# A hybrid decoder step on 8 cores: a whole-tile schedule for the sample layers, and the final norm's scaling on Pool

## Chip, cores and metric

The kernel runs on all 8 cores of one Trainium2 chip, each with its own sequences and no traffic between cores. The metric is device time in microseconds of the slowest core; less is better. The kernel before takes 755.24 us (median of 3 runs, 754.59 to 755.39).

## What is computed

One inference step of a two-layer decoder, for a group of new prompts (per core one sequence of 2048 tokens) and a group of decoding samples (per core 16 sequences of 4 tokens), with d_model 1024. Layer 0 is a gated recurrence, layer 1 a gated causal pooling; a final RMSNorm follows. The reference, cut:

```python
def recurrent_layer(x, conv_buf, h0, pos, g, w_in, conv_w, conv_b, w_r, b_r, w_i, b_i, lam, w_out):
    u = rmsnorm(x, g)
    xb, gate = jnp.split(u @ w_in, 2, axis=-1)
    xc, new_buf = causal_conv(xb, conv_buf, conv_w, conv_b)          # 4 taps
    hs, hT = rg_lru(xc, h0, pos, w_r, b_r, w_i, b_i, lam)             # h = a*h + b over time
    y = (hs.astype(x.dtype) * jax.nn.silu(gate)) @ w_out
    return x + y, new_buf, hT.astype(x.dtype)

def pool_layer(x, pool_buf, pos, g, w_in, w_grp, b_grp, scale, w_out):
    u = rmsnorm(x, g)
    xb, gate = jnp.split(u @ w_in, 2, axis=-1)
    ...                                # means over windows 2, 4, 8, 16, minus xb
    z = (jnp.einsum('btgi,gij->btgj', pooled, w_grp).reshape(B, T, D_POOL) + b_grp) * scale
    y = (z * jax.nn.silu(gate)) @ w_out
    return x + y, ext[:, -P:]
# y_prompt = rmsnorm(hp, final_norm); y_sample = rmsnorm(hs, final_norm)
```

The conv, recurrence and pooling states go in and out for the sample group and out for the prompt group.

## The kernel before

Work goes through five tiles in a row: four prompt tiles of 512 tokens (four subtiles of 128 rows), then one sample tile of 64 rows. All weights stay in SBUF in bf16. A tile passes layer 0, layer 1 and the final norm; the next tile's first norm is woven into the end of the one before.

Layer 0 and layer 1 treat the 1024 channels as 8 chunks of 128 partitions, two chunks at a time (`j` = 0 to 3). For a pair, `A1pe` projects it on PE (L463: 8 matmuls for each of four outputs), `A1evac` puts the carried state in front of the new columns in `EXT` (Pool copies the state in at L527, DVE or ACT evacuates PSUM behind it at L530 or L533, Pool copies the new state out at L536), `conv` makes four DVE instructions a chunk (L553, L557), `CASTRI` and `TANHV` cast, run the gate matmuls and tanh, `E0a` makes exponentials and logarithms on ACT (L594 to L603), `E0b` the recurrence: one scan a chunk for prompts (L619), eight small DVE instructions a chunk for the sample tile (L626, L629); Pool gates the result into `HG` (L634). Layer 1 has `P1` (pooling adds, L664, L671) and `Z1` (group matmuls, Identity on ACT at L697, gating on DVE at L700). `out_part1` (L481) multiplies the first six chunks with `W_out` before the last pair is done, `out_part2` (L496) the last two, and DVE adds to the residual in `XB` (L502).

A norm is `N1` (square with sum, Ln, Exp on ACT, L407 to L411), `N2` (scaling to bf16 on Pool, L419), `N3` (transposes on PE, L431) and `N4` (evacuation on DVE, L441). `final_norm` is `N1` and one DVE instruction in place (L510) per subtile; `store_y` and the next `load_x` stand on SP's queue behind it. At the very end `fm_to_rows` transposes the carried states on PE and copies them out of PSUM on DVE (L810), and 22 stores of states follow the 4 of `y_s` on SP's queue.

Order on every engine is the program's order of calls: a scheduler class (`Sched`) appends each instruction to its engine's list and makes it wait for the last writer and the readers of the buffers (`Buf`) that it names, on its own engine too. In program order the tile loop calls `out_part2` of layer 1, the next tile's first norm (`norm_pipeline`), `final_norm` of the four subtiles, `store_y`, and then layer 0 of the next tile.

Of the kernel before, what the change touches and what calls it, by code (L numbers as in the profile page):

```python
# [9 lines left out]
AF = mybir.ActivationFunctionType  # L10
ALU = mybir.AluOpType
# [3 lines left out]
NCH = 8  # L15
SEQ = 2048
T = 512
NSEQ_S = 16
STEPS = 4
TS = NSEQ_S * STEPS  # L20
EPS = 1e-6
POOL_W = (2, 4, 8, 16)
LN_HALF = float(np.log(0.5))

V_ANORM, V_CW0, V_CB, V_BR, V_BI, V_LAM, V_BNORM, V_BGRP, V_BSCALE = 0, 1, 5, 6, 7, 8, 9, 10, 11
# [26 lines left out]
class Sched:  # L52
# [46 lines left out]
    def run(self, eng, fn, reads=(), writes=(), deps=()):  # L99
        w = self._waits(eng, self._hazards(reads, writes, deps))  # L100
        key = "E_" + eng
        self.semcnt[key] += 1
        ev = Ev(key, self.semcnt[key])
        self.ops[eng].append((w, fn, key, 1))
        self._commit(ev, reads, writes)
        return ev
# [37 lines left out]
def build_program():  # L144
# [32 lines left out]
    with ExitStack() as es:  # L177
        S = Sched(nc, es)
# [4 lines left out]
        W_in = [sb("W_in0", [128, NCH, 2 * D], BF16), sb("W_in1", [128, NCH, 2 * D], BF16)]  # L183
        W_out = [sb("W_out0", [128, NCH, D], BF16), sb("W_out1", [128, NCH, D], BF16)]
        W_r = sb("W_r", [128, NCH, 128], BF16)
        W_i = sb("W_i", [128, NCH, 128], BF16)
        W_grp = sb("W_grp", [128, 8, 256], BF16)
        XBt = [sb("XB0", [128, 4, D], F32), sb("XB1", [128, 4, D], F32)]
        XSreg = sb("XSreg", [128, D], F32)
        UT = sb("UT", [128, NCH, T], BF16)  # L190
        HG = sb("HG", [128, NCH, T], BF16)
        EXTW = 15 + T + 1
        EXTt = [sb("EXT%d" % i, [128, EXTW], F32) for i in range(2)]
        TMP = sb("TMP", [128, 4096], F32)
        TRt = [sb("TR%d" % i, [128, T], F32) for i in range(2)]
        XCBt = [sb("XCB%d" % i, [128, T], BF16) for i in range(2)]
        A2Mt = [sb("A2M%d" % i, [128, T], F32) for i in range(2)]
        Ht = [sb("H%d" % i, [128, T], F32) for i in range(2)]
        FN = sb("FN", [128, D], F32)
# [13 lines left out]
        H0s = sb("H0s", [128, NCH, 3 * NSEQ_S], F32)  # L213
        H1s = sb("H1s", [128, NCH, 15 * NSEQ_S], F32)
        HSTs = sb("HSTs", [128, NCH, NSEQ_S], F32)
# [12 lines left out]
        bEXT = [Buf("ext0"), Buf("ext1")]  # L228
# [50 lines left out]
        def vcol(c, r):  # L279
            return VT[:, c, r:r + 1]  # L280
# [206 lines left out]
        def out_part2(l, tl, s):  # L487
            b, np_ = tl.xb, tl.npart
            for half in range(2):
                psi = 2 * s + half  # L490
                k0 = 6 if psi < NACC[l] else 0

                def f(e, half=half, psi=psi, k0=k0):
                    last = None
                    for k in range(k0, NCH):
                        last = e.matmul(PS[psi][0:np_, :], lhsT=HG[:, k, s * 128:s * 128 + np_],  # L496
                                        rhs=W_out[l][:, k, half * 512:(half + 1) * 512],
                                        start=(k == 0), stop=(k == NCH - 1))
                    return last
                S.run("pe", f, reads=bHGc + bW_out[l], writes=[bPS[psi]])  # L500
                Xh = XBt[b][0:np_, s, half * 512:(half + 1) * 512]
                S.run("dve", lambda e, Xh=Xh, psi=psi: e.tensor_tensor(out=Xh, in0=PS[psi][0:np_, :], in1=Xh, op=ALU.add),  # L502
                      reads=[bPS[psi], bXB[b][s]], writes=[bXB[b][s]])

        def final_norm(tl, s):
            b, np_ = tl.xb, tl.npart
            N1(tl, s, ("fin", s))
            ssc, bSS = rstd_of[("fin", s)]
            X = XBt[b][0:np_, s, :]
            S.run("dve", lambda e: e.scalar_tensor_tensor(out=X, in0=X, scalar=ssc, in1=FN[0:np_, :], op0=ALU.mult,  # L510
                                                          op1=ALU.mult), reads=[bXB[b][s], bSS, bFN], writes=[bXB[b][s]])

        def A1pe(l, tl, j):
            cs = (2 * j, 2 * j + 1)
# [191 lines left out]
        def layer0(tl):  # L706
            A1pe(0, tl, 0)
            A1evac(0, tl, 0)
            A1silu(0, tl, 0)
            CASTRI(tl, 0)  # L710
            TANHV(tl, 0)
            A1pe(0, tl, 1)
            for j in range(4):
                if j + 1 <= 3:
                    A1evac(0, tl, j + 1)
                if j == 3:
                    out_part1(0, tl)
                E0a(tl, j)
                if j + 1 <= 3:
                    A1silu(0, tl, j + 1)  # L720
                    CASTRI(tl, j + 1)
                E0b(tl, j)
                if j + 1 <= 3:
                    TANHV(tl, j + 1)
                if j + 2 <= 3:
                    A1pe(0, tl, j + 2)

        def layer1(tl, next_tl):
            guard = []
            for bb in alias_bufs:  # L730
                guard.append(bb.w)
                guard.extend(bb.readers())
            A1pe(1, tl, 0)
            A1evac(1, tl, 0)
            A1silu(1, tl, 0)
            A1pe(1, tl, 1)
            S.wait_only("dve", guard)
            P1(tl, 0)
            for j in range(4):
                if j + 1 <= 3:  # L740
                    A1evac(1, tl, j + 1)
                    A1silu(1, tl, j + 1)
                    P1(tl, j + 1)
                if j == 3 and next_tl is not None:
                    for s in range(next_tl.nsub):
                        N1(next_tl, s, ("l0", s))
                    for s in range(min(2, next_tl.nsub)):
                        N2(next_tl, s, ("l0", s))
                if j == 3:
                    out_part1(1, tl)  # L750
                Z1(tl, j)
                if j + 2 <= 3:
                    A1pe(1, tl, j + 2)
            lastdve = Ev("E_dve", S.semcnt["E_dve"])
            for bb in alias_bufs:
                bb.add_read(lastdve)

        SRX = [XBt[1][:, i, :] for i in range(4)]
        for j in range(3):
            S.dma(lambda e, j=j: e.dma_start(out=SRX[0][j * 16:(j + 1) * 16, :], in_=st_conv[:, j, :]), "ld_sr",  # L760
# [15 lines left out]
        for ti, tl in enumerate(tiles):  # L776
            nxt = tiles[ti + 1] if ti + 1 < len(tiles) else None
            if nxt is not None and ti + 1 != 1:
                load_x(nxt)
            layer0(tl)  # L780
            while wq:
                maybe_casts()
            for s in range(tl.nsub):
                out_part2(0, tl, s)
            norm_pipeline(tl, "l1")
            if ti == 0:
                state_transposes()
                load_x(tiles[1])
            layer1(tl, nxt)
            for s in range(tl.nsub):  # L790
                out_part2(1, tl, s)
            if nxt is not None:
                ns = nxt.nsub
                norm_pipeline(nxt, "l0", n1_done=range(ns), n2_done=range(min(2, ns)))
            for s in range(tl.nsub):
                final_norm(tl, s)
            store_y(tl)
# [93 lines left out]
```

How the kernel before makes its waits and increments, by code:

```python
            def body(eng):  # L126
                for (w, fn, inc, amt) in self.ops[engname]:
                    for (s, v) in w:
                        eng.wait_ge(sems[s], v)
                    if fn is None:
                        continue
                    inst = fn(eng)
                    inst.then_inc(sems[inc], amt)
```

## Time and profile before

| | before |
|---|---|
| median of 3 runs | 755.24 us |
| the profiled execution | 753.84 us |
| its span, first to last instruction (core 6) | 752.1 us |
| spans of the 8 cores | 748.9 to 752.1 us |
| PE busy | 495.4 us, 66% |
| DVE busy | 468.3 us, 62% |
| ACT busy | 384.7 us, 51% |
| POOL busy | 165.3 us, 22% |
| chain that ended last, by engine | PE 37%, DVE 25%, ACT 17%, issue 14%, POOL 2% |

All times are read on the slowest core. Busy shares are means over the whole span; the "chain that ended last" is followed back from the last instruction to what released it, step by step, so its shares add up over engines. Each prompt tile takes about 154 us, the sample tile and the tail the last 100 us.

### The profile page before, as it was taken

The page shows a single profiled execution, that of the slowest core. Times are in us where ns is not written, and L with a number is a line of the kernel's source. Part 1 is how long each engine was busy: PE and PEld are TensorE (multiplying, and loading weights), DVE is VectorE, ACT ScalarE, POOL GpSimd, SP SyncE. Part 2 cuts the span into 40 slices and gives each one's busy share as a digit, 9 for nine tenths or more (in the row PEclk, how much of TensorE's full clock was granted, in tenths as well). Part 3 has the DMA queues.
Part 4 walks back from the last instruction along what each step waited for, and adds up shares of the span by engine and source line. Part 5 has one row for each costly group of instructions (what it writes and reads, how often), then busy time and mean ns, then how long its engine had stood idle before and what let it go on. Part 6 is the DMA issues. An engine that isn't in the chain of part 4 may idle for free.

```text
span 752.0 us, 9087 instructions; the slowest of 8 cores (748.9 to 752.1 us)
## 1 busy us (share of the span) xinstructions
PE 495.4 (66%) x2316; PEld 224.1 (30%) x2352; DVE 468.3 (62%) x758; ACT 384.7 (51%) x698; POOL 165.3 (22%) x307
## 2 busy tenths in 40 slices
PE   0566584978657578968556879767567697624452
PEld 0222233433322233423222334332223343222332
DVE  0668846582867763829688447386885565665345
ACT  1277742454377842453777534536874343467230
POOL 4213422120113232211023232110223221011310
PEclk9997786998977797989986879899877798955577
DMA  8999960300230000001500000003000000020004
GB/s 180 154 165 160 156 115 7 113 1 0 113 112 1 0 0 1 1 1 40 184 1 1 0 1 1 1 1 126 2 0 1 0 2 0 1 113 1 1 1 85
DMA packets 19512, 34.67 MB, mean 46 GB/s; under 512 B 3203, under 2 KB 12419, under 8 KB 19462
## 3 DMA queue, kind: packets, MB, share of 16 engines
q0 software_dynamic: 13552, 13.63, 13.1%
q1 hardware_dynamic: 5910, 20.46, 8.8%
q8 instruction: 20, 0.33, 0.2%
q14 instruction: 30, 0.25, 0.1%
HBM read 37.75 MB, written 9.97 MB: 63 GB/s over the span
## 4 chain that ended last, share of the span: by engine, by line
PE 37%; DVE 25%; ACT 17%; issue 14%; POOL 2%; DMA 2%; DVEq 1%; ACTq 0%; POOLq 0%; SPq 0%
PE PS L463 18%; PE PS L481 13%; DVE TMP L557 5%; ACT JUNK L407 4%; DVE H L619 4%; PE PS L496 3%; DVE XB L510 2%; DVE UT L441 2%; DVE EXT L530 2%; DVE TMP L616 2%; DVE TMP L553 2%; DMA XSreg<-vecs 2%; ACT A2M L594 1%; ACT L594 1%; ACT TR L603 1%
## 5 line engine op out<-in xcount | busy, mean ns | idle before, releaser
L463 PE MATMUL PS<-UT,W_in 128*128 128x512 bf16 (+1 forms) x1260 | 272.9, 382 | 17.4 <-DVE UT L441 14.2
L463 PEld LDWEIGHTS PS<-UT,W_in 128*128 128x128 bf16 x1280 | 122.4, 111 | 166.3 <-issue 70.2
L481 PE MATMUL PS<-W_out,HG 128*128 128x512 bf16 (+1 forms) x352 | 99.7, 449 | 35.4 <-ACT SS L411 12.7
L575 PE MATMUL PS<-XCB,W_r 128*128 128x512 bf16 (+1 forms) x40 | 17.7, 443 | 113.8 <-ACT XCB L565 68.6
L557 DVE SCALAR_TENSOR_TENSOR TMP<-EXT,VT,TMP 128x512 f32<-128x512 f32 (+1 forms) x120 | 78.9, 658 | 12.8
L407 ACT ACTIVATE JUNK<-XB 128x1024 uint8<-128x1024 f32 (+1 forms) x51 | 53.3, 1045 | 59.7 <-DVE XB L502 59.7
L481 PEld LDWEIGHTS PS<-W_out,HG 128*128 128x128 bf16 (+1 forms) x360 | 40.2, 114 | 95.9 <-issue 68.1
L419 POOL TENSOR_SCALAR XSreg<-XB,SS 128x1024 bf16<-128x1024 f32 (+1 forms) x34 | 38.4, 1133 | 135.9 <-ACT SS L411 52.9
L502 DVE TENSOR_TENSOR XB<-PS,XB 128x512 f32<-128x512 f32 (+1 forms) x68 | 45.0, 688 | 33.9 <-PE PS L496 30.5
L533 ACT ACTIVATE EXT<-PS 128x512 f32<-128x512 f32 (+1 forms) x40 | 20.9, 523 | 80.7 <-PE PS L463 60.4
L700 DVE TENSOR_TENSOR HG<-A2M,TMP 128x512 bf16<-128x512 f32 (+1 forms) x40 | 22.8, 595 | 59.5 <-ACT A2M L697 59.2
L545 ACT ACT_TABLE_LOAD x25 | 32.1, 1283 | 47.4 <-PE PS L463 47.1
L619 DVE TENSOR_TENSOR_SCAN H<-TR,HSTp,TMP 128x512 f32<-128x512 f32 x32 | 53.4, 1669 | 3.7 <-DVE TMP L616 1.0
L496 PE MATMUL PS<-W_out,HG 128*128 128x512 bf16 (+1 forms) x180 | 43.7, 395 | 14.6 <-DVE HG L700 10.7
L545 ACT ACTIVATE TMP<-PS 128x512 f32<-128x512 f32 (+1 forms) x80 | 38.9, 521 | 27.2 <-PE PS L463 25.7
L431 PE MATMUL PS<-IDENTB,XSreg 128*128 128x128 bf16 (+1 forms) x272 | 24.8, 249 | 40.5 <-DVE UT L441 9.9
L664 DVE TENSOR_TENSOR TMP<-EXT 128x512 f32<-128x512 f32 (+7 forms) x40 | 25.2, 629 | 42.1 <-ACT EXT L533 41.7
L578 ACT ACTIVATE TR<-PS,DER 128x512 f32<-128x512 f32 (+1 forms) x40 | 24.4, 610 | 45.4 <-DVE H L619 31.4
L441 DVE TENSOR_TENSOR UT<-PS,VT 128x1024 bf16<-128x1024 bf16 (+1 forms) x34 | 39.5, 1187 | 11.7 <-PE PS L431 11.4
L697 ACT ACTIVATE A2M<-PS,DER,VT 128x512 f32<-128x512 f32 (+1 forms) x40 | 25.9, 702 | 39.2 <-PE PS L692 39.2
L584 DVE SCALAR_TENSOR_TENSOR TMP<-TMP 128x512 f32<-128x512 f32 (+1 forms) x40 | 25.5, 638 | 30.0 <-ACT TMP L581 30.0
L634 POOL TENSOR_TENSOR HG<-H,TMP 128x512 bf16<-128x512 f32 (+1 forms) x40 | 43.5, 1087 | 0.0
(97 smaller groups left out, 606.6 us busy)
## 6 DMA issues: line engine op xcount, KB each, us to landing
XB<-x_p SPq DMA_DIRECT2D x4, 2048.0 KB, 9.4
y_p<-XB SPq DMA_DIRECT2D x4, 2048.0 KB, 7.2
W_in<-a_w_in POOLq DMA_DIRECT2D x4, 1024.0 KB, 31.5
W_in<-b_w_in POOLq DMA_DIRECT2D x4, 1024.0 KB, 25.9
W_out<-a_w_out POOLq DMA_DIRECT2D x2, 1024.0 KB, 52.5
W_out<-b_w_out POOLq DMA_DIRECT2D x2, 1024.0 KB, 27.6
XB<-st_pool SPq DMA_DIRECT2D x15, 64.0 KB, 5.8
o_pool_s<-TMP SPq DMA_DIRECT2D x15, 64.0 KB, 2.0
```

Source lines behind the costliest of these rows:

```text
L407: S.run("act", lambda e: e.activation(out=junk, in_=X, func=AF.Square, accum_out=ssc), reads=[bXB[b][s]], writes=[bJUNK, bSS])
L419: S.run(N2_ENG, lambda e: e.tensor_scalar(out=xs, in0=X, scalar1=ssc, scalar2=0.0, op0=ALU.mult, op1=ALU.add), reads=[bXB[b][s], bSS], wri ...
L441: S.run("dve", lambda e: e.tensor_tensor(out=UT[:, :, s * 128:s * 128 + np_], in0=tbv, in1=gbc, op=ALU.mult), reads=[bPS[tb], bVT], writes ...
L463: last = e.matmul(PS[psi][:, 0:Tt], lhsT=W_in[l][:, k, m * 128:(m + 1) * 128], rhs=UT[:, k, 0:Tt], start=(k == 0), stop=(k == NCH - 1))
L481: last = e.matmul(PS[psi][0:np_, :], lhsT=HG[:, k, s * 128:s * 128 + np_], rhs=W_out[l][:, k, half * 512:(half + 1) * 512], start=(k == 0) ...
L496: last = e.matmul(PS[psi][0:np_, :], lhsT=HG[:, k, s * 128:s * 128 + np_], rhs=W_out[l][:, k, half * 512:(half + 1) * 512], start=(k == 0) ...
L502: S.run("dve", lambda e, Xh=Xh, psi=psi: e.tensor_tensor(out=Xh, in0=PS[psi][0:np_, :], in1=Xh, op=ALU.add), reads=[bPS[psi], bXB[b][s]], ...
L545: S.run("act", lambda e, q=q, ci=ci: e.activation(out=SG[q][:, 0:Tt], in_=PS[3 + 2 * ci][:, 0:Tt], func=AF.Silu), reads=[bPS[3 + 2 * ci]], ...
L557: S.run("dve", lambda e, k=k: e.scalar_tensor_tensor(out=xc, in0=ext[:, k * St:k * St + Tt], scalar=vcol(c, V_CW0 + k), in1=xc, op0=ALU.mu ...
L619: S.run("dve", lambda e, h=h, a=a, bt=bt, c=c: e.tensor_tensor_scan(out=h, data0=a, data1=bt, initial=HST[:, c, 0:1], op0=ALU.mult, op1=AL ...
L634: S.run("pool", lambda e, h=h, c=c, q=q: e.tensor_tensor(out=HG[:, c, 0:Tt], in0=h, in1=SG[q][:, 0:Tt], op=ALU.mult), reads=[bH[ci], bSG[q ...
L697: S.run("act", lambda e, mi=mi, c=c, zt=zt: e.activation(out=zt, in_=PS[6 + mi][:, 0:Tt], func=AF.Identity, scale=vcol(c, V_BSCALE), bias= ...
```

## The change

`final_norm` no longer uses DVE: Pool scales the subtile in place by its rstd, and then multiplies it in place by the weight row `FN`, two instructions instead of one. This holds for all five tiles.

The sample tile no longer uses `layer0` and `layer1` but `sample_layers`, which treats all 8 chunks at once. Per layer it issues all 128 projection matmuls as one group into two PSUM banks, one copy of all states in, one evacuation, one Silu. In layer 0 the convolution keeps its 8 + 24 instructions (per chunk, since the coefficients differ by chunk), and so do the tanh (16) and the Exp with per-chunk scales (8 + 8); the cast, Ln, second Exp, the products and each recurrence step are single instructions over all chunks (512 or 128 columns). In layer 1 the pooling adds run per window group (two chunks), 14 instructions instead of 28; Identity stays per chunk. One tracking buffer stands for each whole tile, where each chunk of a pair had its own before. `out_part1` is not called for the sample tile; `out_part2` does all 8 contraction steps there (16 matmuls).

The diff, cut (the new layer 1 and the tail of `sample_layers`, which hands its events back to the old buffers, left out in part):

```diff
...
-                k0 = 6 if psi < NACC[l] else 0
+                k0 = 6 if (psi < NACC[l] and tl.opened) else 0
...
-            S.run("dve", lambda e: e.scalar_tensor_tensor(out=X, in0=X, scalar=ssc, in1=FN[0:np_, :], op0=ALU.mult,
-                                                          op1=ALU.mult), reads=[bXB[b][s], bSS, bFN], writes=[bXB[b][s]])
+            S.run("pool", lambda e: e.tensor_scalar(out=X, in0=X, scalar1=ssc, scalar2=0.0, op0=ALU.mult, op1=ALU.add),
+                  reads=[bXB[b][s], bSS], writes=[bXB[b][s]])
+            S.run("pool", lambda e: e.tensor_tensor(out=X, in0=X, in1=FN[0:np_, :], op=ALU.mult),
+                  reads=[bXB[b][s], bFN], writes=[bXB[b][s]])
...
+        def sample_layers(tl, which):
...
+            bs = {k: Buf("s_" + k) for k in ("ext", "sg", "v", "xc", "xcb", "tr", "m", "h", "pt0", "pt1", "zt", "pl")}
...
+                inproj_all(0)
+                run("pool", lambda e: e.tensor_copy(out=ext[:, :, 0:HL], in_=H0s[:, :, :]), reads=bH0[False], writes=[bs["ext"]])
+                run("dve", lambda e: e.tensor_copy(out=ext[:, :, HL:EW], in_=xbps), reads=[bPS[2]], writes=[bs["ext"]])
+                run("pool", lambda e: e.tensor_copy(out=H0s[:, :, :], in_=ext[:, :, Tt:EW]), reads=[bs["ext"]], writes=bH0[False])
+                run("act", lambda e: e.activation(out=sg, in_=gps, func=AF.Silu), reads=[bPS[3]], writes=[bs["sg"]])
+                for c in range(NCH):
+                    run("dve", lambda e, c=c: e.tensor_scalar(out=xc[:, c, :], in0=ext[:, c, 0:Tt], scalar1=vcol(c, V_CW0),
+                                                              scalar2=vcol(c, V_CB), op0=ALU.mult, op1=ALU.add),
+                        reads=[bs["ext"], bVT], writes=[bs["xc"]])
+                for k in range(1, 4):
+                    for c in range(NCH):
+                        run("dve", lambda e, c=c, k=k: e.scalar_tensor_tensor(
+                            out=xc[:, c, :], in0=ext[:, c, k * St:k * St + Tt], scalar=vcol(c, V_CW0 + k), in1=xc[:, c, :],
+                            op0=ALU.mult, op1=ALU.add), reads=[bs["ext"], bVT, bs["xc"]], writes=[bs["xc"]])
+                run("act", lambda e: e.activation(out=xcb, in_=xc, func=AF.Copy), reads=[bs["xc"]], writes=[bs["xcb"]])
...
+                for c in range(NCH):
+                    run("act", lambda e, c=c: e.activation(out=m[:, c, :], in_=tr[:, c, :], func=AF.Exp, scale=K2[:, c:c + 1],
+                                                           bias=K2[:, c:c + 1]), reads=[bs["tr"], bDER], writes=[bs["m"]])
+                run("act", lambda e: e.activation(out=m, in_=m, func=AF.Ln, scale=-1.0, bias=1.0), reads=[bs["m"]], writes=[bs["m"]])
...
+                for st in range(STEPS):
+                    sl = slice(st * St, (st + 1) * St)
+                    prev = HSTs[:, :, :] if st == 0 else h[:, :, (st - 1) * St:st * St]
+                    run("dve", lambda e, sl=sl, prev=prev: e.tensor_tensor(out=h[:, :, sl], in0=tr[:, :, sl], in1=prev, op=ALU.mult),
+                        reads=[bs["tr"], bs["h"]] + bHST[False], writes=[bs["h"]])
...
-            layer0(tl)
+            tl.opened = tl.prompt
+            if tl.prompt:
+                layer0(tl)
+            else:
+                sample_layers(tl, 0)
...
-            layer1(tl, nxt)
+            if tl.prompt:
+                layer1(tl, nxt)
+            else:
+                sample_layers(tl, 1)
...
```

## Rows read from the trace of the kernel before

**Rows 1.** The chain of waits near the third handover: start us, us, who, count.

```profile
503.21 3.42 DVE XB L510 x3
```

**Rows 2.** Timeline of that handover: start us, us, engine, line, form, count [idle before].

```profile
500.67 0.18 POOL L527 COPY EXT<-H0p 128x3 f32<-128x3 f32 x1
...
503.44 8.75 PE L463 MATMUL PS<-UT,W_in 128*128 128x512 bf16 x31 [1.55 <-DVE UT L441]
...
507.98 0.69 DVE L530 COPY EXT<-PS 128x512 f32<-128x512 f32 x1
```

**Rows 3.** Timeline, where the sample tile begins.

```profile
649.23 0.20 ACT L411 ACTIVATE SS<-SS 128x1 f32<-128x1 f32 x1
...
653.27 1.09 PE L463 MATMUL PS<-UT,W_in 128*128 128x64 bf16 x32 [1.38 <-DVE UT L441]
...
657.71 0.22 DVE L530 COPY EXT<-PS 128x64 f32<-128x64 f32 x1
```

**Rows 4.** Timeline, later stations of the sample tile.

```profile
690.96 4.78 PE L481 MATMUL PS<-W_out,HG 128*64 128x512 bf16 x12 [1.76 <-POOL HG L634]
...
701.71 1.06 ACT L407 ACTIVATE JUNK<-XB 64x1024 uint8<-64x1024 f32 x1 [6.96 <-DVE XB L502]
...
706.68 2.91 PE L463 MATMUL PS<-UT,W_in 128*128 128x64 bf16 x48 [0.94 <-DVE UT L441]
...
730.62 1.06 ACT L407 ACTIVATE JUNK<-XB 64x1024 uint8<-64x1024 f32 x1 [2.98 <-DVE XB L502]
```

**Rows 5.** Pool's groups by form: line, form, count | busy us, mean ns | idle.

```profile
L634 POOL TENSOR_TENSOR HG<-H,TMP 128x512 bf16<-128x512 f32 x32 | 40.9, 1278 | 0.0
...
L419 POOL TENSOR_SCALAR XSreg<-XB,SS 128x1024 bf16<-128x1024 f32 x32 | 36.1, 1131 | 123.9 <-ACT SS L411 41.0 <-ACT JUNK L407 35.4 <-DVE XB L502 27.1
...
L527 POOL COPY EXT<-H1s 128x240 f32<-128x240 f32 x8 | 3.3, 415 | 0.4 <-DVE XCB L671 0.2 <-DVE HG L700 0.2
...
L634 POOL TENSOR_TENSOR HG<-H,TMP 128x64 bf16<-128x64 f32 x8 | 2.5, 318 | 0.0
```

**Rows 6.** Line L634 alone: min/median/max ns, first and last start.

```profile
L634 POOL TENSOR_TENSOR HG<-H,TMP x40: 313/1260/1778, 60.4 to 698.3; 128x512 bf16<-128x512 f32 x32, 128x64 bf16<-128x64 f32 x8
```

**Rows 7.** Timeline, DVE's scan alone and beside a Pool product.

```profile
530.35 1.28 DVE L619 TENSOR_TENSOR_SCAN H<-TR,HSTp,TMP 128x512 f32<-128x512 f32 x1
...
532.22 1.26 POOL L634 TENSOR_TENSOR HG<-H,TMP 128x512 bf16<-128x512 f32 x1
...
532.32 2.24 DVE L619 TENSOR_TENSOR_SCAN H<-TR,HSTp,TMP 128x512 f32<-128x512 f32 x1
```

**Rows 8.** Timeline, chained small instructions in sample layer 0.

```profile
658.04 0.35 DVE L553 TENSOR_SCALAR TMP<-EXT,VT 128x64 f32<-128x64 f32 x1
...
658.50 1.06 DVE L557 SCALAR_TENSOR_TENSOR TMP<-EXT,VT,TMP 128x64 f32<-128x64 f32 x3
...
664.53 0.44 ACT L594 ACTIVATE A2M<-TR,DER 128x64 f32<-128x64 f32 x1
...
665.06 0.26 ACT L597 ACTIVATE A2M<-A2M 128x64 f32<-128x64 f32 x1
```

**Rows 9.** Groups by form from 650 to 752 us.

```profile
L697 ACT ACTIVATE A2M<-PS,DER,VT 128x64 f32<-128x64 f32 x8 | 2.8, 406 | 8.1 <-PE PS L692 8.1
...
L664 DVE TENSOR_TENSOR TMP<-TMP 128x256 f32<-128x256 f32 x2 | 0.9, 426 | 0.2
...
L664 DVE TENSOR_TENSOR TMP<-TMP 128x128 f32<-128x128 f32 x2 | 0.6, 292 | 0.2
```

**Rows 10.** Timeline of the tail.

```profile
733.75 1.28 DVE L510 SCALAR_TENSOR_TENSOR XB<-XB,SS,FN 64x1024 f32<-64x1024 f32 x1 [3.23 <-ACT SS L411]
...
735.16 1.72 SPq L392 DMA_DIRECT2D y_s<-XB  x4
...
747.04 3.14 SPq L832 DMA_DIRECT2D o_pool_s<-TMP  x7
```

**Rows 11.** Windows, sample layer 0: stretch, length, busy us of PE, PEld, DVE, ACT, POOL.

```profile
657.70:698.80 41.10, 12.08 (x124) 8.15 (x124) 25.09 (x121) 25.31 (x69) 6.86 (x31) 0.54 0.13 52
```

106 lines of the change are left out of this document (added).

## The prediction

> **What bounds the kernel now.** No single engine does: PE is busy 66% of the span, DVE 62%, ACT 51%. I read the chain of waits first, because it says which work ended last at each moment. Around the handover from one prompt tile to the next it runs through DVE's final-norm products, three of the four in 3.42 us [rows 1]; the change takes exactly these away. So I opened the timeline of that handover [rows 2]. Pool is free from 500.67, when it makes the small copy of the carried state into EXT; PE starts the next tile's input projection at 503.44; DVE comes to its evacuation into EXT (L530) at 507.98, directly behind the four products. The convolution, ACT's casts and all of layer 0 hang on that evacuation. The reader should see that Pool's copy at 500.67 is *ahead* of need by 7.3 us. There are three such handovers between prompt tiles, alike in this; a fourth leads into the sample tile [rows 3]. The sample tile itself runs from its first projection at 653.27 to the last residual add, after which ACT starts the last norm at 730.62 [rows 4]: a latency chain of small instructions, with every engine mostly idle.
>
> **Part 1, the final norm on Pool: its price.** Each of the four subtiles of a prompt tile had one DVE instruction of about 1.2 us and gets two Pool instructions. The scaling is the shape of L419: 1.12 to 1.13 us [rows 5]. The product with FN has no row of its own (1024 columns, two f32 inputs, f32 out). The nearest is L634, two f32 inputs, bf16 out: 0.318 us at 64 columns and 1.26 us at 512 (median; the mean has a few disturbed ones) [rows 5, 6]. A line through both gives 2.1 ns a column, so 2.34 us at 1024. Lower bound 1.26 (as if 1024 cost what 512 do), upper bound 2 x 1.78 = 3.56, twice the slowest 512 [rows 6]; I take 2.34, by the two points. The product waits for the scaling on the same engine, 0.1 us. A pair is 3.58 us (2.5 to 4.8), four are 14.3 us. I hide none of it, since what hid it on DVE's side was only PE's projection.
>
> **Where it stands on the path.** In Pool's queue the eight instructions come after the next tile's last scaling (L419) and before its EXT copy (L527). That copy and DVE's L530 both write EXT, so L530 waits for it. Queued behind it on DVE are the convolutions; behind them wait ACT's cast, PE's gate matmuls and the next input projection in PE's order. Pool starts at 500.67 instead of copying, ends at 515.0, copies 0.2, and L530 starts at 515.3 instead of 507.98 [rows 2]. That is +7.3 us at each of three handovers: 21.9 us. DVE's 4.86 us are saved, but they lie inside the wait. Nothing later in layer 0 is slack against the convolution, so I carry the shift through whole. PE also stands idle longer between its two first projections and may run the next one slower; I add 0.3 us each (0 to 1.3), 1.0 in all. The sum is +22.9 us. The store of the finished tile and the load behind it on SP's queue come 7 us later; the load is needed more than 100 us later and costs nothing. Should the pair cost only 2.5 us, the three handovers cost 9 us; at 4.8 us they cost 36.
>
> Does the moved work collide on the way? DVE's scan takes 1.28 us alone and 2.24 beside a Pool product [rows 7], so two-input work of both engines does collide. In the handover DVE has nothing with two SBUF inputs left to do, so I charge nothing here.
>
> **Part 2, layer 0 of the sample tile.** All in the clock of the kernel before. The rstd of tile 3's first subtile is ready at 649.4 [rows 3]; Pool's four pairs run 649.5 to 663.8. The state copy (8 x 48 columns) is bounded by one 240-column copy, 0.41 us, and twice that; I take 0.6: 664.4. The projection (128 matmuls, 34 ns each [rows 3]) has been done since 657.7, so Pool sets the start. One bulk evacuation ends at 665.2; before, DVE began at 657.71 [rows 3].
> - Convolution: still 8 + 24 instructions of 64 columns, all on one buffer, so each waits for the one in front. Three chained ones span 1.06 us, a pitch of 0.39; behind a tensor_scalar it is 0.46 [rows 8]. 8 x 0.46 + 24 x 0.39 = 13.0: 678.3. Before, only the first chunk's four stood on the path before ACT could go on.
> - Cast 0.6 and 16 gate matmuls 1.2, with handoffs: 680.4. 16 tanh, alternating between two tiles, 0.2 each (estimate): 683.7. One table load 1.3: 685.0.
> - 8 exponentials into one buffer, pitch 0.53 [rows 8]: 689.2; Ln and Exp on 512 columns 0.73 each: 690.7; 8 more exponentials: 694.9.
> - 8 recurrence steps on 128 columns, 0.29 busy [rows 9] + 0.11 wait: 698.1; one gating product: 698.9.
> - out_part1 is gone, so 16 output matmuls stand on the path instead of 4. 12 took 4.78 [rows 4], the rest at the faster pace: 5.6 (5.5 to 6.8). With the add: 705.6.
>
> Before, ACT's norm started at 701.71 [rows 4], so layer 0 ends 3.9 us later. Without Pool's 6.7 us it would end 2.8 earlier: that is all that fewer table loads (one Exp load instead of four) and fewer recurrence steps bring, because what overlapped before now stands in one line.
>
> **Layer 1.** The norm takes the same 4.97 us [rows 4]. Then 128 matmuls ahead of anything else: 34 to 61 ns each [rows 3, 4], 4.4 to 7.8; I take 6.4. Evacuation 0.75. Fourteen pooling instructions of 128 to 576 columns: 0.29 us at 128, 0.43 at 256 [rows 9], by that slope 5.6 busy, plus 14 waits of 0.11 and 0.5 for Pool's state copy beside them: 7.6. 16 group matmuls 1.3. Eight Identity of 0.41 + 0.1 [rows 9], chained on one buffer: 4.1. Product 0.75, 16 output matmuls 5.6, add 0.75. The last norm starts at 738.1 instead of 730.6: +7.5, of which 3.6 is layer 1's own.
>
> On the 0.5: the Trainium skill, "SBUF — State Buffer", section "SBUF: two separate sides", says that DVE with two SBUF inputs and GpSimd exclude each other for a whole instruction. By it the first pooling add would wait for the whole 1920-column state copy, some 2.0 us by [rows 5], and the end would be 1.5 us later; the scan's 0.96 us excess beside a 1.26 us product [rows 7] points that way.
>
> **The tail.** Before, the last product started at 733.75, the y_s stores issue at 735.16, and DVE's state copies only run after that product [rows 10]. After: norm 3.1, Pool's pair 3.6, so y_s issues at 745.0, 9.8 later. But DVE's copies no longer wait for the norm, and SP can issue without a pause: 1.72 + 22 issues in about 9.1 (the last seven take 3.14 [rows 10]) + 1.9 to landing. The end is 757.8 against 752.1. The tail gives back 4.1 of the 9.8: **+5.7 us** for the whole sample part (-3 to +14).
>
> **Sum.** 22.9 + 5.7 = 28.6 us. Span 752.1 becomes 780.7; the profiled execution, 753.84, becomes 782.4. That execution is 1.4 below the median of 755.24, which becomes **784**.
>
> **Rivals.**
> - *Instruction count decides in the sample tile.* DVE's part of sample layer 0 falls from 120 instructions to 44. Over that layer DVE was busy for 25.1 of 41.1 us [rows 11]; its 44 instructions make some 15 (32 of the convolution 9.7, the rest 5). If the path shrinks by what DVE no longer does, that is 10 us in layer 0, and some 4 in layer 1 with half the instructions. Pool's delay of the start (6.7) and of y_s (2.4) stays: 22.9 + 9.1 - 14 = +18: 773. Against it: the 0.39 pitch on 0.285 us of work [rows 8] is a wait for the previous result, which fewer instructions on one buffer keep, while the chunk pairs of before overlapped on three engines. Chance 0.12. The Trainium skill, "VectorE: DVE Perf Modes", section "Rules for kernel authors", tells authors of chained DVE ops to minimise the op count, not the semaphores, which is this rival's rule.
> - *Pool is slower than the line.* With the upper bound, 4.8 us a pair: handovers 36.6 + 1, the sample part 5.7 + 4.9 for its later start + 1.2 for the last pair: 49 us, 805. For it: the 1.78 us instance; against it: the median of 1.26 [rows 6]. Chance 0.05.
> - *Not slower: Pool's pairs are hidden.* It decides at a pair of 1.75 us, where EXT's copy comes at 507.9 as before. If Pool streamed both in under that, L530 would start with PE's first result near 506, 2 us earlier at each of three handovers (-6), the sample start and y_s would not be late (5.7 - 9.1 = -3.4), together -9.4: 746. It needs the two-input product below 0.6 us at 1024 columns, while it takes 1.26 at 512 [rows 6]. Or the delay is swallowed later in layer 0, for which I see no slack. Chance 0.05, of which 0.02 end within 0.2% of before.
>
> **Numbers.** My own sum has 0.78, with its own range 775 to 793 (handovers +-3, layer-1 clock and conv pitch +-5). The range of 769 to 797 takes in the first rival and leaves out most of the other two. Under 0.2% (1.5 us) cannot be told from no change. Chances: faster 0.03, same 0.02, slower 0.95.
>
> **What would show it.** In the changed profile: Pool's product with FN at 2.3 us and eight such instructions in a row; EXT's copy at the end of them; DVE idle about 12 us in front of L530 with Pool as releaser, at each handover; in the sample tile the 32 convolution instructions in one run of 13 us; y_s issued behind Pool; SP's stores in one unbroken run. Wrong would be: a product under 1.3 us, an L530 that starts near 508, or a sample tile clearly shorter than 77 us between the first projection and the last norm.

## The result

The changed kernel takes 788.4 us (median of 8 runs, 786.76 to 789.19) against 754.73 us (8 runs, 754.3 to 755.69): 1.0442 times the time before, 95% interval 1.0431 to 1.0454. It is 33.7 us slower. The forecast of 784 lies 4.4 us below it and its range holds it. The profiled execution took 788.36 us. In some executions the cores of one die show a lower granted clock and the time is some per cent longer; the ratios to before leave these out.

First the page of the changed kernel: span, busy time of each engine, and the last chain by engine.

```profile
span 786.8 us, 8692 instructions; the slowest of 8 cores (781.7 to 786.8 us)
...
PE 498.7 (63%) x2352; PEld 221.5 (28%) x2352; DVE 436.1 (55%) x644; ACT 372.6 (47%) x650; POOL 216.4 (27%) x298
...
PE 40%; DVE 21%; ACT 14%; issue 14%; POOL 6%; DMA 2%; DVEq 1%; POOLq 0%; ACTq 0%; SPq 0%
```

DVE lost 32 us of work and ACT 12, and yet the kernel is 33.7 us longer; Pool, 2% of the chain before, is 6% of it now. The new Pool instructions by form (count | busy us, mean ns of one | idle before):

```profile
L512 POOL TENSOR_TENSOR XB<-XB,FN 128x1024 f32<-128x1024 f32 x16 | 37.5, 2346 | 2.4 <-POOL XB L510 0.2
...
L510 POOL TENSOR_SCALAR XB<-XB,SS 128x1024 f32<-128x1024 f32 x16 | 17.9, 1119 | 15.8 <-DVE XB L502 15.8
```

The price that was read off a line through two points of [rows 5, 6] was 2.34 us for the product and 1.12 for the scaling; the chip took 2.346 and 1.119.

The third handover, in the timeline that answers [rows 2] (start, us, engine, line, form [idle before <- releaser]):

```profile
519.38 1.12 POOL L510 TENSOR_SCALAR XB<-XB,SS 128x1024 f32<-128x1024 f32 x1
...
522.12 8.75 PE L463 MATMUL PS<-UT,W_in 128*128 128x512 bf16 x32 [1.55 <-DVE UT L441]
...
533.71 0.19 POOL L529 COPY EXT<-H0p 128x3 f32<-128x3 f32 x1
...
534.00 0.69 DVE L532 COPY EXT<-PS 128x512 f32<-128x512 f32 x1 [12.02 <-POOL EXT L529]
```

Pool's copy of a 3-column state (L527 before, L529 now) used to come 7.3 us ahead of need. It now stands behind 14.3 us of norm, and DVE's evacuation (now L532), whose PSUM data PE had long finished, waits 12 us for it. DVE's waits, summed (engine, line <- releaser: us in all, times, longest), show the three such waits of 12 us, one per handover, and a short one:

```profile
DVE EXT L532 <- POOL EXT L529: 36.5, 4, 12.1
```

The sample tile, answering [rows 3, 4]:

```profile
678.63 3.89 PE L782 MATMUL PS<-UT,W_in 128*128 128x64 bf16 x128 [1.38 <-DVE UT L441]
...
689.30 0.50 POOL L797 COPY TMP<-H0s 128x384 f32<-128x384 f32 x1
689.91 0.69 DVE L798 COPY TMP<-PS 128x512 f32<-128x512 f32 x1 [11.53 <-POOL TMP L797]
690.71 3.59 DVE L802 TENSOR_SCALAR TMP<-TMP,VT 128x64 f32<-128x64 f32 x8
694.41 8.85 DVE L807 SCALAR_TENSOR_TENSOR TMP<-TMP,VT 128x64 f32<-128x64 f32 x23
...
710.51 4.17 ACT L827 ACTIVATE A2M<-TR,DER 128x64 f32<-128x64 f32 x8
...
724.69 6.56 PE L496 MATMUL PS<-W_out,HG 128*64 128x512 bf16 x16 [18.98 <-DVE HG L844]
...
732.20 1.06 ACT L407 ACTIVATE JUNK<-XB 64x1024 uint8<-64x1024 f32 x1 [11.73 <-DVE XB L502]
...
737.17 5.57 PE L782 MATMUL PS<-UT,W_in 128*128 128x64 bf16 x128 [0.94 <-DVE UT L441]
...
743.63 1.92 POOL L856 COPY H1s<-TMP 128x1920 f32<-128x1920 f32 x1 [6.62 <-ACT TMP L855]
744.01 1.68 DVE L873 SCALAR_TENSOR_TENSOR XCB<-TMP 128x128 bf16<-128x128 f32 x1
...
746.65 0.29 DVE L873 SCALAR_TENSOR_TENSOR XCB<-TMP 128x128 bf16<-128x128 f32 x1
...
753.04 3.89 ACT L888 ACTIVATE H<-PS,DER,VT 128x64 f32<-128x64 f32 x8 [7.69 <-PE PS L883]
...
757.98 5.29 PE L496 MATMUL PS<-W_out,HG 128*64 128x512 bf16 x16 [5.04 <-DVE HG L891]
...
764.22 1.06 ACT L407 ACTIVATE JUNK<-XB 64x1024 uint8<-64x1024 f32 x1 [7.30 <-DVE XB L502]
```

From the first projection (678.63) to the last norm (764.22) it takes 85.6 us; before it took 77.4 (653.27 to 730.62, [rows 3, 4]). The projection is done at 682.5 and nobody can use it until Pool's queue comes to L797 at 689.30.

Last the tail, answering [rows 10]:

```profile
771.14 1.71 SPq L392 DMA_DIRECT2D y_s<-XB  x4
...
773.77 0.23 SPq L965 DMA_DIRECT2D o_lru_p<-TMP  x1
...
774.52 1.27 SPq L970 DMA_DIRECT2D o_conv_s<-TMP  x3
775.22 4.24 DVE L958 COPY TMP<-PS 16x512 f32<-16x512 f32 x6 [5.58 <-DMA o_lru_p<-TMP]
776.76 0.32 SPq L973 DMA_DIRECT2D o_lru_s<-TMP  x1
778.15 3.54 SPq L976 DMA_DIRECT2D o_pool_s<-TMP  x8
```

SP stands still twice, from 775.79 to 776.76 and from 777.08 to 778.15. DVE's copies of the sample states wait 5.58 us for the store of `o_lru_p`, because they reuse its staging rows, and that store was issued behind `y_s`.

The table cuts the span at the same stations in both kernels, on the slowest core of each (6 before, 5 after). A handover runs from the first residual add (L502) to the next tile's first evacuation, a "stretch" from there to the next tile's first add.

| term | before | after | change | forecast |
|---|---|---|---|---|
| three handovers | 17.21, 15.53, 15.52 | 24.60, 22.85, 22.85 | +22.0 | +21.9 |
| three stretches between | 138.57, 138.18, 138.13 | 138.23, 141.11, 137.48 | +1.9 | +1.0 |
| sample layer 0, first projection to norm | 48.44 | 53.57 | +5.1 | +3.9 |
| sample layer 1, norm to norm | 28.91 | 32.02 | +3.1 | +3.6 |
| tail, last norm to end | 21.5 | 22.6 | +1.1 | -1.8 |
| sum | | | +33.2 | +28.6 |

The one piece between these terms, from the first add ahead of the sample tile to that tile's first projection, is 7.16 us long in both. The slowest core rose by 34.7 us, of which 1.4 lies ahead of the first handover (182.98 and 184.35 us to its first add), where the change does nothing; the other 33.3 are the table's sum but for rounding. The mean span of the eight cores rose by 33.2 us (751.0 to 784.2).

### The profile page after: what moved, and what is told of

It reads as the page before. It is cut to its first block, busy times and chain, and to the rows that moved or that the text cites. A ratio compares the mean times of both kernels' runs of the same rounds, so it can differ in the third digit from the quotient of the medians.

```text
span 786.8 us, 8692 instructions; the slowest of 8 cores (781.7 to 786.8 us)
## 1 busy us (share of the span) xinstructions
PE 498.7 (63%) x2352; PEld 221.5 (28%) x2352; DVE 436.1 (55%) x644; ACT 372.6 (47%) x650; POOL 216.4 (27%) x298
## 4 chain that ended last, share of the span: by engine, by line
PE 40%; DVE 21%; ACT 14%; issue 14%; POOL 6%; DMA 2%; DVEq 1%; POOLq 0%; ACTq 0%; SPq 0%
PE PS L463 19%; PE PS L481 12%; DVE TMP L559 5%; PE PS L496 5%; ACT JUNK L407 3%; DVE H L621 3%; POOL XB L510 2%; DVE EXT L532 2%; DVE TMP L618 2%; DMA XSreg<-vecs 2%; DVE TMP L555 2%; POOL XB L512 1%; POOL XSreg L419 1%; PE PS L694 1%; DVE XB L502 1%
## 5 line engine op out<-in xcount | busy, mean ns | idle before, releaser
L463 PE MATMUL PS<-UT,W_in 128*128 128x512 bf16 x1024 | 263.5, 423 | 11.0 <-DVE UT L441 11.0
L481 PE MATMUL PS<-W_out,HG 128*128 128x512 bf16 x336 | 92.6, 446 | 28.9 <-ACT SS L411 12.8
L577 PE MATMUL PS<-XCB,W_r 128*128 128x512 bf16 x32 | 16.7, 523 | 105.2 <-ACT XCB L567 64.3
L559 DVE SCALAR_TENSOR_TENSOR TMP<-EXT,VT,TMP 128x512 f32<-128x512 f32 x96 | 72.1, 751 | 10.3
L496 PE MATMUL PS<-W_out,HG 128*128 128x512 bf16 (+1 forms) x208 | 52.8, 415 | 34.1 <-DVE HG L844 19.0
L502 DVE TENSOR_TENSOR XB<-PS,XB 128x512 f32<-128x512 f32 (+1 forms) x68 | 44.9, 688 | 44.8 <-PE PS L496 41.4
L481 PEld LDWEIGHTS PS<-W_out,HG 128*128 128x128 bf16 x336 | 36.7, 111 | 86.5 <-issue 59.2
L431 PE MATMUL PS<-IDENTB,XSreg 128*128 128x128 bf16 (+1 forms) x272 | 26.2, 258 | 39.6 <-POOL XSreg L419 14.3
L532 DVE COPY EXT<-PS 128x512 f32<-128x512 f32 x32 | 22.0, 688 | 51.3 <-POOL EXT L529 36.5
L547 ACT ACTIVATE TMP<-PS 128x512 f32<-128x512 f32 x64 | 36.0, 595 | 27.1 <-PE PS L463 25.8
L666 DVE TENSOR_TENSOR TMP<-EXT 128x512 f32<-128x512 f32 (+3 forms) x32 | 22.3, 697 | 37.4 <-ACT EXT L535 37.0
L636 POOL TENSOR_TENSOR HG<-H,TMP 128x512 bf16<-128x512 f32 x32 | 40.9, 1277 | 0.0
L580 ACT ACTIVATE TR<-PS,DER 128x512 f32<-128x512 f32 x32 | 21.9, 685 | 39.9 <-DVE H L621 34.4
```

The lines of the kernel that those rows point to most:

```text
L463: last = e.matmul(PS[psi][:, 0:Tt], lhsT=W_in[l][:, k, m * 128:(m + 1) * 128], rhs=UT[:, k, 0:Tt], start=(k == 0), stop=(k == NCH - 1))
L532: S.run("dve", lambda e, ext=ext, ci=ci: e.tensor_copy(out=ext[:, HL:HL + Tt], in_=PS[2 + 2 * ci][:, 0:Tt]), reads=[bPS[2 + 2 * ci]], writ ...
L547: S.run("act", lambda e, q=q, ci=ci: e.activation(out=SG[q][:, 0:Tt], in_=PS[3 + 2 * ci][:, 0:Tt], func=AF.Silu), reads=[bPS[3 + 2 * ci]], ...
L559: S.run("dve", lambda e, k=k: e.scalar_tensor_tensor(out=xc, in0=ext[:, k * St:k * St + Tt], scalar=vcol(c, V_CW0 + k), in1=xc, op0=ALU.mu ...
L636: S.run("pool", lambda e, h=h, c=c, q=q: e.tensor_tensor(out=HG[:, c, 0:Tt], in0=h, in1=SG[q][:, 0:Tt], op=ALU.mult), reads=[bH[ci], bSG[q ...
```

## The experiments

My theory: the handover's 22 us are Pool's queue order, nothing else; the new sample layers save little because one tracking buffer per tile chains instructions that don't need each other; the tail is held by a staging buffer. The rivals: the new sample layers cost most of it; Pool is slow because it shares something with DVE rather than because of its place in the queue; the sample tile's chain is bound by instruction count.

### Each part alone

The first kernel is the one before with only the final norm's two Pool instructions, as the diff shows; the second is the changed kernel with the same lines turned back.

```diff
-            S.run("dve", lambda e: e.scalar_tensor_tensor(out=X, in0=X, scalar=ssc, in1=FN[0:np_, :], ...
+            S.run("pool", lambda e: e.tensor_scalar(out=X, in0=X, scalar1=ssc, scalar2=0.0, ...
+            S.run("pool", lambda e: e.tensor_tensor(out=X, in0=X, in1=FN[0:np_, :], op=ALU.mult), ...
```

> Only the final norm is moved to Pool; the sample tile keeps the old layers. My theory (Pool's queue order): the time from the first residual add of a tile's end to the next tile's first evacuation is 22.85 us as in the changed kernel (15.52 before), three times; 18.2 (11.6) into the sample tile; the tail 1.1 longer; with about 2 us of slower PE in between, 786 us. Rival (the new sample layers carry a large part of the loss): about 775. Rival (the new sample layers gain and hide some of the loss): over 790.

> Only the new sample layers; the final norm stays on DVE. My theory (chained waits take back what fewer instructions give): the handovers are those of before, and the sample tile from its first evacuation to the end takes 95.8 us against 94.35: 756 us. Rival (instruction count decides): 14 us less than before, 741.

Norm alone: 786.16 us, 1.0419 (1.0401 to 1.0436) times before. Layers alone: 756.0 us, 1.0014 (1.0003 to 1.0024). Together they would add to +32.2; the change has +33.7. Norm alone, the third handover:

```profile
535.09 0.69 DVE L532 COPY EXT<-PS 128x512 f32<-128x512 f32 x1 [12.03 <-POOL EXT L529]
```

The 12 us wait is there with the old sample tile, and the three handovers are 24.59, 22.84 and 22.85 us. With the layers alone they are 17.2 to 17.5, 15.6 and 15.5, as before. So the norm carries the loss, and the new sample layers by themselves are worth +1 us: layer 0 goes from 44.0 to 42.4 us (evacuation to the next norm), layer 1 from 28.9 to 31.9. The rival that these layers cost most of it falls.

### Is it the product, or where it stands?

Two kernels on the changed one. The first leaves the product with `FN` out, so its `y` outputs lack that factor. The second copies the carried states of the next prompt tile's first pair ahead of the final norm in Pool's order. In this order:

```diff
-            S.run("pool", lambda e: e.tensor_tensor(out=X, in0=X, in1=FN[0:np_, :], op=ALU.mult), ...
```

```diff
+            if nxt is not None and nxt.prompt:
+                nxt.copied = True
+                for ci in range(2):
+                    S.run("pool", lambda e, ci=ci: e.tensor_copy(out=EXTt[ci][:, 0:3], in_=H0p[:, ci, :]), ...
             for s in range(tl.nsub):
                 final_norm(tl, s)
```

> The changed kernel with Pool's product with FN left out, so that y lacks the final norm's weight; Pool keeps one instruction of 1.12 us a subtile. My theory has a break-even at 1.75 us of Pool work a subtile: the handover is now set by PE's first result, 13.5 us against 15.52 before and 22.85 after; total about 748 us. Rival (the move costs by something other than Pool's duration, such as a longer wait between engines): the handover stays above 15.5 and the total above 755.

> The changed kernel with the two small state copies of the next prompt tile's first pair put ahead of the final norm in Pool's order; the same work otherwise. If only the queue order costs: the evacuation starts at 13.5 us after the first add instead of 22.85, the convolution keeps its pace, and the three handovers give back 28 us: 760. If Pool's products also block DVE's two-input convolution steps as the scan was blocked, the convolution stretches over Pool's run and ACT's cast of the second chunk comes only some 3 us earlier than in the changed kernel: about 778. If the order is not the cause: 788.

Scaling only took 754.25 us in one profiled execution; six of its cores span 744.9 to 747.2, two 750.9 and 752.7, of which the last section tells. The second handover on core 3:

```profile
340.54 4.39 POOL L510 TENSOR_SCALAR XB<-XB,SS 128x1024 f32<-128x1024 f32 x4
343.70 8.73 PE L463 MATMUL PS<-UT,W_in 128*128 128x512 bf16 x32 [1.98 <-DVE UT L441]
344.88 0.18 POOL L527 COPY EXT<-H0p 128x3 f32<-128x3 f32 x1
347.43 0.69 DVE L530 COPY EXT<-PS 128x512 f32<-128x512 f32 x1 [3.87 <-PE PS L463]
```

With 4.4 us in front of it instead of 14.3 Pool's copy is early again and the evacuation waits for PE: by this Pool's pairs hurt from the point at which they outlast PE's first output, though no run lies between 4.4 and 14.3 us. The handovers are 14.4 to 16.7 us, not the 13.5 I expected, since PE's first output comes only 3.7 us after its start in these rows.

Copies first took 777.87 us, 1.0304 (1.0283 to 1.0325). On core 4 the evacuation now comes 16.7, 14.9 and 14.4 us after the first add, 8 us earlier than in the changed kernel at each of three handovers, yet only 10.5 of the 33.7 us are back. The stretches behind the handovers became 4.4 to 5.0 us longer. Core 4, third handover:

```profile
517.36 0.69 DVE L533 COPY EXT<-PS 128x512 f32<-128x512 f32 x1 [3.58 <-PE PS L463]
...
519.05 5.69 DVE L560 SCALAR_TENSOR_TENSOR TMP<-EXT,VT,TMP 128x512 f32<-128x512 f32 x3
520.07 2.60 POOL L512 TENSOR_TENSOR XB<-XB,FN 128x1024 f32<-128x1024 f32 x1
...
525.45 1.78 DVE L556 TENSOR_SCALAR TMP<-EXT,VT 128x512 f32<-128x512 f32 x1
...
527.33 2.46 DVE L560 SCALAR_TENSOR_TENSOR TMP<-EXT,VT,TMP 128x512 f32<-128x512 f32 x3
```

The three convolution instructions take 5.69 us beside Pool's norm and 2.46 once it is over; the one with a single SBUF tensor input (L556) takes 1.78 instead of 0.55, and Pool's product 2.60 instead of 2.35. From its first evacuation to the end of its convolution the pair takes 12.4 to 13.0 us at the three handovers instead of 7.8, and ACT's cast of the second chunk comes only 2.7 to 3.8 us earlier than in the changed kernel. So both theories held a part. In the changed kernel it is the order; with the order mended, the two engines hold each other up. The Trainium skill, "SBUF — State Buffer", section "SBUF: two separate sides", states an exclusive lock on a port pair, held for a whole instruction, between Pool and a DVE instruction that has two SBUF inputs or runs in a two-port mode. The second of the first three L560 agrees: it has two SBUF inputs, started at 520.57 and ended at 523.22, 0.55 us after Pool's product (520.07 + 2.60), and takes 0.75 us alone. L556 ended at 527.23, 0.29 us after the next product (524.35 + 2.59); whether it ran in a two-port mode no run shows.

### What chains the sample tile

In the changed kernel `xc`, `tr`, `m`, `v` and `zt` are each one tracking buffer, so the instruction for chunk 1 waits for that of chunk 0. Here each chunk has its own; count and order of the instructions stay.

```diff
+            bc = {k: [Buf("s_%s%d" % (k, c)) for c in range(NCH)] for k in ("xc", "tr", "m", "v", "zt")}
...
-                        reads=[bs["ext"], bVT, bs["xc"]], writes=[bs["xc"]])
+                        reads=[bs["ext"], bVT, bc["xc"][c]], writes=[bc["xc"][c]])
...
```

> The changed kernel with one tracking buffer per chunk in the sample layers (convolution, tanh, exponentials, Identity), so that an instruction no longer waits for an unrelated one in front of it on its own engine; the same instructions in the same order. My theory (the chained waits cost the sample tile): the 32 convolution instructions fall from 13.0 to about 7 us, the 16 exponentials from 8.5 to 5.3, the 8 Identity from 3.9 to 2.4; 11 us less than the changed kernel, 777. Rival (the pitch is the instructions' own price, and only their number counts): 788, the convolution still 13 us.

It took 776.91 us, 1.0298 (1.0282 to 1.0314) times before and 11.5 us less than the changed kernel. From the evacuation to the end it takes 86.1 instead of 96.9 us. Core 3:

```profile
690.83 2.19 DVE L803 TENSOR_SCALAR TMP<-TMP,VT 128x64 f32<-128x64 f32 x8
...
692.94 4.78 DVE L808 SCALAR_TENSOR_TENSOR TMP<-TMP,VT 128x64 f32<-128x64 f32 x24
...
704.51 2.76 ACT L828 ACTIVATE A2M<-TR,DER 128x64 f32<-128x64 f32 x8
...
743.21 2.48 ACT L889 ACTIVATE H<-PS,DER,VT 128x64 f32<-128x64 f32 x8 [7.69 <-PE PS L884]
```

The convolution takes 6.9 us (690.83 to 697.72) instead of 13.0 (690.71 to 703.72), the first eight exponentials 2.76 instead of 4.17, Identity 2.48 instead of 3.89. The same instructions in the same order, without the waits for a neighbour's result, take about half the time on DVE: 0.20 us each instead of 0.39 for the 24. The Trainium skill, "VectorE: DVE Perf Modes", section "Rules for kernel authors", tells authors of chained instructions to minimise their count and not the semaphores. Here DVE's count stayed and 6.1 us of its convolution went with the waits, so for unrelated instructions that a tracker has chained the measurement speaks against it.

### The tail's staging buffer

```diff
+        LRS = XBt[1][:, 0, :]
-        fm_to_rows(lambda c: HSTs[:, c, :], bHST[False], 16, 4, 5, SR[1], bSR[1])
-        S.dma(lambda e: e.dma_start(out=o_lru_s, in_=SR[1][0:16, :]), "st_m1", reads=bSR[1])
+        fm_to_rows(lambda c: HSTs[:, c, :], bHST[False], 16, 4, 5, LRS, [bXB[1][0]])
+        S.dma(lambda e: e.dma_start(out=o_lru_s, in_=LRS[0:16, :]), "st_m1", reads=[bXB[1][0]])
```

> The changed kernel with the sample group's recurrence state staged in a part of XB that is free by then, instead of the row buffer from which the prompt group's state is still being stored. My theory (DVE's copies wait 5.6 us for that store to land, and SP's queue then pauses): SP's stores run without a pause and the end comes 2.9 us earlier, 785.5. Rival (SP's own issue time sets the end): 788.4, no change.

Its four executions, 785.93, 788.89, 793.16 and 813.71 us (1.0461 times before, 1.0409 to 1.0513), scatter by more than the 2.9 us in question and settle nothing; I read the profile of the first. From the sample tile's evacuation to the end it takes 95.4 us instead of 96.9 on all cores: 1.5 of the 2.9 I expected. Core 4:

```profile
773.64 1.26 SPq L970 DMA_DIRECT2D o_conv_s<-TMP  x3
774.16 2.88 DVE L958 COPY TMP<-PS 128x512 f32<-128x512 f32 x4 [4.01 <-DMA o_conv_p<-TMP]
...
775.00 0.37 SPq L974 DMA_DIRECT2D o_lru_s<-XB  x1
775.72 3.55 SPq L977 DMA_DIRECT2D o_pool_s<-TMP  x8
```

The wait moved to the next reused rows, those of `o_conv_p`, and SP's pauses shrank from 2.04 to 0.45 us (774.90 to 775.00, 775.37 to 775.72). That is the gain of 1.5. Of the rest of the 2.9, 0.45 are these pauses, and 0.9 is not staging: taken without pauses, the 26 issues of the changed kernel span 11.7 us where I had reckoned 10.8.

### Without Pool: spreading the products

If the handover is bound by what stands between PE's first output and the evacuation, DVE's own products can move into its waits. On the kernel before, two of the four products go into DVE's waits in the next tile's first pair, and the store of `y` and the next load follow them.

```diff
             CASTRI(tl, 0)
+            if tl.late is not None:
+                final_product(tl.late, 2)
             TANHV(tl, 0)
+            if tl.late is not None:
+                store_y(tl.late)
...
```

> The kernel before, with the final norm's product left on DVE but two of the four products of a prompt tile put into DVE's waits in the next tile's first pair; the store and the next load follow them. My theory (only what lies on DVE ahead of the first evacuation costs): the handover falls from 15.5 to 14.4 us, where PE's first result sets it, three times: 751.5. Rival (nothing to be had there, PE and ACT set the first pair anyway): 755.

750.84 us, 0.9951 (0.9936 to 0.9967). Core 1, third handover; L514 and L534 are L510 and L530 of before:

```profile
497.08 2.47 DVE L514 SCALAR_TENSOR_TENSOR XB<-XB,SS,FN 128x1024 f32<-128x1024 f32 x2
...
500.47 0.69 DVE L534 COPY EXT<-PS 128x512 f32<-128x512 f32 x1 [0.92 <-PE PS L464]
...
508.13 1.28 DVE L514 SCALAR_TENSOR_TENSOR XB<-XB,SS,FN 128x1024 f32<-128x1024 f32 x1
```

The evacuation comes 14.1 us after the first add (486.34) and waits for PE; before it was 15.5. The three handovers of this core shrink by 2.4, 1.1 and 1.4 us; more they cannot give while PE's first output is what they wait for. On core 0, the slowest, they shrink by 0.5, 1.2 and 1.1 us; the last section has its first one. The change lost 7.3 at each.

### A version that beats both

It puts together what the runs showed: DVE's products spread as above, the new sample layer 0 with a buffer per chunk, the old sample layer 1, the three prompt states copied and stored ahead of the last product, and `o_lru_s` staged apart.

```diff
-                sample_layers(tl, 1)
+                layer1(tl, nxt)
...
+        final_product(tiles[4], 0)
+        store_y(tiles[4])
         fm_to_rows(lambda c: H0s[:, c, :], bH0[False], 48, 2, 3, SR[3], bSR[3])
...
```

> The products on DVE spread as in the run above, the new layer 0 with a buffer per chunk for the sample tile, the old layer 1 there, and at the end the three prompt states copied and stored ahead of the last product. By the terms: handovers -3.3, sample layer 0 -1.5 for the new schedule and -9.5 for the split buffers, the tail -5: 736. Rival (each saving is hidden behind another engine once the others are gone): 745 or more.

736.99 us, 0.976 (0.9735 to 0.9785) times before. The sample tile's stations on core 3, its evacuation and the two norms:

```profile
650.72 0.68 DVE L809 COPY TMP<-PS 128x512 f32<-128x512 f32 x1
...
683.26 1.06 ACT L408 ACTIVATE JUNK<-XB 64x1024 uint8<-64x1024 f32 x1 [11.22 <-DVE XB L503]
...
712.82 1.06 ACT L408 ACTIVATE JUNK<-XB 64x1024 uint8<-64x1024 f32 x1 [2.91 <-DVE XB L503]
```

Here the sample layer 0 takes 32.5 us from evacuation to norm (44.0 before), layer 1 29.6 (28.9 before), and the tail 18.1 to the end at 730.9 (21.5 before), 3.4 us less where I expected 5.

## Why the forecast was right, and where it was off

**Price of Pool's pairs.** Right: 3.47 us and the wait of 0.1 against 3.58. The rival of a slower Pool falls with the mean of 2.346 us.

**Handover.** Right in mechanism and size, 22.0 against 21.9. What was named to show it is there: eight Pool instructions in a row, EXT's copy at their end, DVE idle for 12 us with Pool as releaser; and leaving the product out removed the wait. The rival of hidden pairs put its turning point at 1.75 us a pair. The scaling alone, 1.1 us a subtile, lies below it and was hidden.

**Sample layer 0.** +5.1 instead of +3.9. The start (+6.8, from 11.60 to 18.43 us after the first add) and the convolution (13.0) came as forecast. With the layers alone the layer ended 1.6 us earlier than before, not 2.8. The term that was short is the 16 output matmuls: 6.56 us, not 5.6. All of them ran at 0.41 us; the quicker part that I took from [rows 4] came only in layer 1 (5.29).

**Sample layer 1.** +3.1 instead of +3.6, by errors against each other. The projection took 5.57 us instead of 6.4, the output matmuls 5.29 instead of 5.6, and the group matmuls with the eight Identity 5.15 instead of 5.4. Pool's state copy (1.92 us) held one pooling instruction for 1.68 us instead of 0.29, so 1.4 where I charged 0.5. The lock of the Trainium skill, "SBUF — State Buffer", section "SBUF: two separate sides", which the forecast had weighed at 2.0, was nearer: that instruction, the second of the pooling chain, ended 0.14 us after Pool's copy. The first had started 0.02 us ahead of the copy and was not held.

**Tail.** This step failed. I wrote that DVE's copies no longer wait and that SP can issue without a pause, -1.8 us; it was +1.1. I had looked at DVE's wait for the norm and not at the staging rows: `o_lru_p` is stored behind `y_s`, so a later `y_s` holds its rows longer, and with them the copies for `o_lru_s`. SP's two pauses are 2.04 us of the 2.9; the rest is the pace of its stores.

**Instruction count as the sample tile's bound.** This rival falls. The new layers alone cost 1 us where it had a gain of 14, and the same count without the chained waits gave 10.8 us.

**PE slower between its projections.** +1.9 instead of +1.0, all of it in the third prompt tile (+2.9). Window there on core 6, before and after (stretch, length, busy us of PE, PEld, DVE, ACT, POOL, granted clock, DMA share, GB/s):

```profile
354.00:372.00 18.00, 12.88 (x52) 5.22 (x52) 11.89 (x18) 11.11 (x16) 1.53 (x6) 0.91 0.67 233
```

```profile
367.00:385.00 18.00, 9.02 (x26) 3.19 (x27) 11.25 (x17) 9.01 (x13) 1.52 (x6) 0.62 0.64 233
```

The clock granted here went from 0.91 to 0.62 of 2.4 GHz (0.5 is its lower level, 1.2 GHz) behind a handover in which PE stood idle longer. The other two stretches became 0.3 and 0.7 us shorter, with a handover that is as long, so the idle time alone does not explain it; what does stays open.

The terms missed by 2.9 (tail), 1.2 (layer 0), 0.9 (PE) and -0.5 (layer 1), with 0.1 in the handovers the 4.6 us between +28.6 and +33.2.

## What to carry to other kernels

Before work moves to an idle engine, read what stands behind it in that engine's queue: a 0.2 us copy that a whole tile waits for made an "idle" Pool the bound, and what is lost is the part of the added work that outlasts the copy's 7.3 us of lead: 4.4 us of work were hidden, 14.3 cost 7.3. Merging many small instructions gains little when one tracking buffer then chains what was independent; give each independent part its own buffer first (10.8 us here). When a store moves later, look for every buffer that its landing frees.

## What the runs showed of the hardware

Cores that run the same program on the same shapes were granted different clocks at the same place of it, and stayed apart to the end. With the products spread, core 0 spans 749.4 us and core 1 742.6. One window of each, the five us that begin 10 us after the first add of their first handover, core 0 first (columns as above):

```profile
193.78:198.78 5.00, 3.02 (x13) 1.52 (x14) 4.76 (x5) 0.00 (x0) 0.09 (x1) 0.55 0.01 3
```

```profile
190.44:195.44 5.00, 2.95 (x19) 1.56 (x20) 5.00 (x6) 0.00 (x0) 0.08 (x1) 1.00 0.01 3
```

In the two stretches of five us in front of it both were granted 0.66 and then 1.00, with PE busy for the same time to 0.05 us. Then core 0 was granted 0.55 and core 1 1.00, and in some 3.0 us of PE's work 13 matmuls ran on the one and 19 on the other. Core 0 reaches that handover 3.3 us later (183.78 and 180.44), of which 1.7 are there 25 us into the span, and leaves it 5.3 later (200.52 and 195.26). Two such cores in the profiled execution with the scaling only, two here and one in the last kernel, all with 0.55 in that window, set the time of the chip, since the metric is the slowest core: the other six cores of the spread kernel end 5.6 to 7.0 us earlier. What sets a core on the one course or the other was not tried.

The second surprise is how far DVE and Pool hold each other up: a DVE instruction with one SBUF tensor input went from 0.55 to 1.78 us and Pool's product from 2.35 to 2.60 when they met. Such a product had started while a DVE instruction with two SBUF inputs was still running (520.07 against its end at 520.46).
